# Score products over 128 rows instead of 68, and another order of casts, weights, look-ups and first tiles

### What is the reference?

```python
h = layer_norm(h, ln_in_g, ln_in_b)
for i in range(2):
    proj = h @ w_in[i]          # q, k, v, forget logits; latent q, kv, rotary key; two gates
    # A: forgetting attention
    decay = cumsum(log_sigmoid(f_logit + fox_f_bias[i]), axis=1)
    s = (q_f @ k_f.T) * 64 ** -0.5 + decay[:, None] - decay[None, :]   # causal, padding masked
    o_fox = softmax(s) @ v_f
    # B: latent attention, 64 plain and 32 rotary rows per head
    s = (q_m @ k_m.T) * 96 ** -0.5
    o_mla = softmax(s) @ v_m
    merged = sigmoid(g_fox) * (o_fox @ fox_w_o[i]) + sigmoid(g_mla) * (o_mla @ mla_w_o[i])
    h = layer_norm(ALPHA * h + merged @ w_out[i], ln1_g[i], ln1_b[i])
    # 16 experts, 2 per token, in one of 4 groups
    h = layer_norm(ALPHA * h + moe(h), ln2_g[i], ln2_b[i])
return h[:, 16:]
```

### What does the change do?

1. In the forgetting attention rows 68 to 127 of both inputs of a score product are filled with a second copy of the head's rows 0 to 59, and the query rows that occur twice are stored at half scale (0.0625 for 0.125). The contraction has 128 rows, and each product is the same sum.
2. In `phase1` the first three tiles are loaded before the weights; the rotary weights and the tiles of ones come in steps -2 and 8 of the loop.
3. In `attention` the casts of experts follow query groups 2 and 6 instead of 4 and 8.
4. In `phase3` only the first half of the branch projections is loaded ahead; the second half, the router's inputs, `wo` and the tiles of `h` follow in steps 1 to 6.
5. In `phase4` three look-ups are issued before the first fetch, then fetches and look-ups alternate.

```diff
+    C.c_qsc = k.dram_in("c_qsc", [128, 1])
...
+    k.dma(C.qsc[:], C.c_qsc, w=["qsc"])
...
 def phase1(k, l, ln_g, ln_b, make_load, Hout, hout_name):
-    k.dma(wv[:], win[:, :, OV:OV + 512], w=["wv"], cast=True)
-    k.dma(wcqf[:], win[:, :, OF:OF + 392], w=["wcqf"], cast=True)
-    k.dma(wckv[:], win[:, :, OCKV:OCKV + 256], w=["wckv"], cast=True)
-    k.pool("memset", wkr[:, :, 32:64], 0.0, w=["wkr"])
-    k.dma(wkr[:, :, 0:32], win[:, :, OKR:OKR + 32], w=["wkr"], cast=True)
-    for s_ in range(3):
-        k.pool("memset", vst[s_][:], 1.0, w=[("vst", s_)])
...
+    for i in range(3):
+        load(i % NX, i)
     load_ln_params(k, ln_g, ln_b)
+    k.dma(wv[:], win[:, :, OV:OV + 512], w=["wv"], cast=True)
+    k.dma(wcqf[:], win[:, :, OF:OF + 392], w=["wcqf"], cast=True)
+    k.dma(wckv[:], win[:, :, OCKV:OCKV + 256], w=["wckv"], cast=True)
+
+    def part_a():
+        for s_ in range(3):
+            k.pool("memset", vst[s_][:], 1.0, w=[("vst", s_)])
...
+        k.pool("memset", wkr[:, :, 32:64], 0.0, w=["wkr"])
+        k.dma(wkr[:, :, 0:32], win[:, :, OKR:OKR + 32], w=["wkr"], cast=True)
+
+    def part_b():
+        k.dve("tensor_scalar", out=wkr[:, :, 64:80], in0=wkr[:, :, 16:32], scalar1=-1.0, scalar2=None, op0=ALU.mult, r=["wkr"], w=["wkr"])
+        k.dve("tensor_copy", out=wkr[:, :, 80:96], in_=wkr[:, :, 0:16], r=["wkr"], w=["wkr"])
...
-        at(lambda i: load(i % NX, i), t + 7)
+        at(lambda i: load(i % NX, i) if i > 2 else None, t + 7)
+        if t == -2:
+            part_a()
+        if t == 8:
+            part_b()
...
-            k.act("activation", out=st_[:, 0:n], in_=C.bank[bk][:, 0:n], func=AF.Copy, scale=0.125, r=[("bank", bk)], w=[SG])
+            k.act("activation", out=st_[:, 0:n], in_=C.bank[bk][:, 0:n], func=AF.Copy, scale=C.qsc[:, 0:1], r=[("bank", bk), "qsc"], w=[SG])
...
 def attention(k, calls, l):
+                jobs.append((x, 2, qT[s_][68:128, :, a:b], q3[0:60, :, a:b], ["QF"], ("qT", (s_, x, 2))))
+                jobs.append((x, 3, kT[s_][68:128, :, a:b], k3[0:60, :, a:b], ["KF"], ("kT", (s_, x, 2))))
...
-        if gi in (4, 8):
-            e = 2 * hpg + (gi == 8)
+        if gi in (2, 6):
+            e = 2 * hpg + (gi == 6)
...
 def phase3(k, l, Hin, hin_name, Hout, hout_name):
-    for h_ in range(2):
+
+    def load_wo(h_):
         for (w_, src, wn) in ((wof, fwo, "wof"), (wom, mwo, "wom")):
             k.dma(w_[:, :, h_ * 512:(h_ + 1) * 512], src[:, :, h_ * 512:(h_ + 1) * 512], w=[(wn, 4 * h_ + c) for c in range(4)], cast=True)
-    k.dma(wo[:], C.w_out[l].rearrange("(kc p) c -> p kc c", p=128), w=["wo"], cast=True)
-    rt.load()
+
+    load_wo(0)
     for i in range(4):
         o_trans(i)
-    for i in range(NX):
-        load_h(i)
-    k.dma(C.gbc[:], bcast_row(C.ln1_g[l], D), w=["gbc"])
-    k.dma(C.bbc[:], bcast_row(C.ln1_b[l], D), w=["bbc"])
...
-        if st == 5:
+        if st == 1:
+            load_wo(1)
+            rt.load()
+            k.dma(C.gbc[:], bcast_row(C.ln1_g[l], D), w=["gbc"])
+            k.dma(C.bbc[:], bcast_row(C.ln1_b[l], D), w=["bbc"])
+        if st == 2:
+            k.dma(wo[:], C.w_out[l].rearrange("(kc p) c -> p kc c", p=128), w=["wo"], cast=True)
+        if 3 <= st < 3 + NX:
+            load_h(st - 3)
+        if st == 6:
             rt.begin()
...
 def phase4(k, l):
-    look(0)
-    fetch(0)
-    look(1)
-    fetch(1)
-    look(2)
-    fetch(2)
-    for t in range(3, 6):
+    for t in range(3):
         look(t)
+    for t in range(3):
+        fetch(t)
+        look(3 + t)
...
-    ATT = [(None, None, C.Vf, 68, 1.0, 0), (None, None, C.Vm, 96, 96 ** -0.5, 512)]
+    ATT = [(None, None, C.Vf, 128, 1.0, 0), (None, None, C.Vm, 96, 96 ** -0.5, 512)]
...
+    c["c_qsc"] = np.where(np.arange(128) % 64 < 60, 0.0625, 0.125).astype(np.float32)[:, None]
```

More of the change, by code:

```diff
@@ L357, in setup @@
     C.padcol = k.sb("padcol", [128, 1], F32)
+    C.qsc = k.sb("qsc", [128, 1], F32)
     C.rowm = k.sb("rowm", [128, NT, NE], F32)
@@ L565, in phase1 @@
     k.ph_off = max(k.ph_off, end_off)
+    for i in range(3):
+        load(i % NX, i)
     load_ln_params(k, ln_g, ln_b)
+    k.dma(wv[:], win[:, :, OV:OV + 512], w=["wv"], cast=True)
[4 more added lines that the diff above has]
+            k.pool("memset", vst[s_][:], 1.0, w=[("vst", s_)])
+        k.dve("tensor_scalar", out=vst[2][:], in0=vst[2][:], scalar1=C.padcol[:, 0:1], scalar2=None, op0=ALU.mult,
+              r=["padcol", ("vst", 2)], w=[("vst", 2)])
+        k.pool("memset", wkr[:, :, 32:64], 0.0, w=["wkr"])
[3 more added lines that the diff above has]
+        k.dve("tensor_copy", out=wkr[:, :, 80:96], in_=wkr[:, :, 0:16], r=["wkr"], w=["wkr"])
     def norm(i):
```

### What does the profiler show before the change?

How to read it: one execution, slowest core, us unless ns; L and a number is a source line. 1 busy time by engine, 2 the same in 40 slices (tenths; PEclk the granted TensorE clock), 3 DMA queues, 4 the chain that set the end, 5 groups by cost and what they waited for, 6 DMA issues and landing times.

```text
span 6180.0 us, 123407 instructions; the slowest of 8 cores (6130.2 to 6180.0 us)
## 1 busy us (share of the span) xinstructions
PE 4978.1 (81%) x39164; PEld 2779.7 (45%) x39164; DVE 2053.7 (33%) x4088; ACT 3294.6 (53%) x3962; POOL 1410.5 (23%) x1464
## 2 busy tenths in 40 slices
PE   5798999998879995677467899999888799847730
PEld 3444555544434443455233455555444344435520
DVE  5542100111114655232683401111111165543258
ACT  4535777789982331223353377777999433212221
POOL 3330000000002433343451200000000134343458
PEclk8796555589999997889698855555999899978965
DMA  6544212233323545887873422221432344369978
GB/s 177 145 130 86 48 31 41 58 63 61 71 46 99 90 110 101 264 307 255 246 248 108 126 42 52 46 56 35 85 66 41 81 92 111 79 171 310 332 267 272
DMA packets 400570, 780.17 MB, mean 126 GB/s; under 512 B 205989, under 2 KB 276517, under 8 KB 375040
## 3 DMA queue, kind: packets, MB, share of 16 engines
q1 hardware_dynamic: 308640, 509.74, 29.1%
q0 software_dynamic: 91296, 262.54, 17.5%
HBM read 602.82 MB, written 330.06 MB: 151 GB/s over the span
## 4 chain that ended last, share of the span: by engine, by line
PE 67%; DMA 12%; DVE 9%; issue 7%; ACT 2%; POOL 1%; another core or an unknown queue 1%; SPq 1%; DVEq 0%; POOLq 0%; ACTq 0%
PE psall L207 67%; DVE lnx L207 3%; DMA out<-lnx 2%; DMA wm_top<-WB,widx 2%; DVE lst L207 1%; DMA wm<-WB 1%; ACT pb L207 1%; DMA orow<-OR 1%; DMA wm_top<-WB 1%; DMA yb<-YG,yidx 1%; POOL lmv L207 1%; DMA wkr<-w_in 0%; DMA kT<-KFx 0%; DVE zr L207 0%
## 5 line engine op out<-in xcount | busy, mean ns | idle before, releaser
L207 ACT ACTIVATE pb<-psall 128x1024 bf16<-128x1024 f32 (+1 forms) x2256 | 2188.9, 1069 | 463.2 <-PE psall L207 426.6
L207 PE MATMUL psall<-qT,kT 68*128 68x512 bf16 (+6 forms) x4896 | 1852.7, 478 | 43.2 <-DMA vv<-Vf 25.8
L207 PEld LDWEIGHTS psall<-vv,pb 128*128 128x128 bf16 x17952 | 1086.4, 117 | 1083.7 <-issue 1042.9
L207 PE MATMUL psall<-vv,pb 128*128 128x65 bf16 x17952 | 1225.2, 220 | 83.8 <-DVE pb L207 16.5
L207 DVE TENSOR_TENSOR pb<-pb,cmask 128x256 bf16<-128x256 bf16 (+1 forms) x656 | 150.3, 263 | 2228.8 <-ACT pb L207 2227.3
L207 ACT ACTIVATE sg<-psall 128x512 bf16<-128x512 f32 (+1 forms) x288 | 160.0, 561 | 625.4 <-PE psall L207 501.4
L207 PEld LDWEIGHTS psall<-qT,kT 68*128 68x128 bf16 (+1 forms) x4896 | 405.0, 117 | 81.8 <-issue 68.5
L207 DVE TENSOR_TENSOR tt<-psall,sg 128x512 f32<-128x512 f32 (+1 forms) x288 | 182.9, 643 | 444.8 <-PE psall L207 287.9
L207 POOL TENSOR_TENSOR mT<-tt,tt 128x512 bf16<-128x512 f32 (+1 forms) x144 | 184.0, 1278 | 623.4 <-DVE tt L207 537.3
L207 PE MATMUL psall<-xT,wm 128*128 128x256 bf16 x1536 | 211.1, 305 | 116.6 <-DVE xT L207 43.3
L207 POOL DMA_DIRECT2D wgm_top<-w_in x16 | 9.1, 570 | 1271.4 <-DVE zr L207 1271.4
(11 more groups left out here) (205 smaller groups left out, 6124.3 us busy)
## 6 DMA issues: line engine op xcount, KB each, us to landing
YG<-ys SPq DMA_DIRECT2D x96, 1024.0 KB
Hs<-lnx SPq DMA_DIRECT2D x132, 512.0 KB
lnx<-Hs SPq DMA_DIRECT2D x131, 512.0 KB
WB<-w_moe POOLq DMA_DIRECT2D x32, 1536.0 KB
wm_top<-WB SPq DMA_DIRECT2D x16, 1536.0 KB
wm<-WB SPq DMA_DIRECT2D x16, 1536.0 KB
lnx<-x SPq DMA_DIRECT2D x33, 512.0 KB
orow<-OR SPq DMA_DIRECT2D x66, 256.0 KB
```

The lines of the kernel that those rows point to most:

```text
L207: ins = getattr(eng, o.meth)(*o.args, **kw)
```

### What were the times without the change?

| | value |
|---|---|
| median of 3 runs (lowest, highest) | 6226.75 us (6186.5, 6291.83) |
| profiled execution, its own time | 6181.5 us |
| its span, slowest core (all cores) | 6180.0 us (6130.2 to 6180.0) |
| PE busy | 4978.1 us (81%) |
| ACT busy | 3294.6 us (53%) |
| DVE busy | 2053.7 us (33%) |
| exponentials on ACT, 2256 | 2188.9 us, 1069 ns each |
| score products of all shapes on PE, 4896 | 1852.7 us, 478 ns each |
| chain that ended last | PE 67%, DMA 12%, DVE 9%, issue 7% |

### Did it help?

Faster: a run takes 7.9% less time than it did.

| | before | after |
|---|---|---|
| median of 4 runs each | 6259.29 us | 5790.56 us |
| lowest, highest | 6186.5, 6325.04 us | 5694.86, 5886.59 us |
| ratio, 95% interval | | 0.921 (0.902 to 0.940) |
| profiled execution | 6181.5 us | 5694.86 us |
| PE busy | 4978.1 us (81%) | 4422.8 us (78%) |

The kernel became 8% faster.

What follows compares the result with a forecast made beforehand. The forgetting attention was taken as bound by TensorE at half clock, the latent attention by ACT's exponentials. 6227 - 384 (attention) - 80 (borders) = 5763, stated as 5750 us because the fastest earlier runs lie 40 us under their median; range 5680 to 5850.

Steps and rivals of the forecast that it cites:

- That rows decide the clock: Forgetting attention: score products of 68 rows hold the clock at 0.50; with 128 rows the high level is expected.
- When the clock fell: Projections to attention: PE ran the projections at 0.97 to 1.0; the clock fell when score products of 68 rows began.
- The size, 384 us for the attention: Forgetting attention: a pair goes from 189 to about 141 us, 48 us saved on each of eight pairs, 384 us.
- the added loads hide: Forgetting attention: the added loads of rows cost no time, since the DMA engines are used to a quarter there.
- That exponentials bind afterwards: Forgetting attention with 128 rows: a pair becomes bound by ACT's exponentials, at about 141 us.
- The borders, 80 us: Reordering at stage borders, with look-ups: together about 90 us, half of which may turn into waits for weights; 80 counted.
- The start of layer 0: Start of the kernel: of the 30.8 us wait for the rotary weights, 20 us is gained.
- The expert cast and the merge weights: Before the merge: 24 us from the last expert casts, and 15 us in each layer from attention rows behind merge weights.
- The start of layer 1: Gathered expert rows wait 29.8 us behind the next layer's weights; 12 us of it is gained.
- the look-ups: Look-ups, counted with the border gains: they bring a few us.
- The price of the other side, 6150 us if the clock stays low: Something else holds the clock; attention stays at 189 us a pair, only borders gain: about 6150 us, within 2% (chance 0.06).

### Why was the prediction right?

The prediction said 5750 us, between 5680 and 5850, from 6227 us. The medians are 6259.29 us before and 5790.56 us after, and the ratio is 0.921. The main cause of the 8%: in the forgetting attention TensorE was granted half its clock while its score products had 68 rows, and the full one with 128. Over both layers that stage fell from 1524.2 to 1133.4 us, 390.8 of the 480.6 us that the mean span lost.

**That rows decide the clock: right.** The prediction argued from the trace of before alone. PE was busy 187.2 of 189 us in a head pair and still had a granted clock of 0.50, while the latent attention, alike but for 96 rows, had 0.99. Idle gaps could thus not be what kept the clock down. The switch is sharp. This is the kernel before around 1273 us, where the latent attention begins, in stretches of 10 us:

```profile
1265.00:1275.00 10.00, 10.00 (x88) 6.33 (x87) 1.32 (x6) 7.88 (x9) 0.00 (x0) 0.50 0.00 1
1275.00:1285.00 10.00, 7.71 (x73) 4.53 (x71) 4.22 (x20) 6.42 (x7) 0.52 (x1) 0.78 0.68 110
1285.00:1295.00 10.00, 8.66 (x107) 4.64 (x105) 2.27 (x9) 8.92 (x10) 0.00 (x0) 1.00 0.46 94
```

TensorE was busy all the time ahead of it at the 1.2 GHz level, and 10 us after the first products of 96 rows it had the 2.4 GHz level. With the 128 rows alone, in the old order of loads, the clock was 0.97 and a pair took 138 us; with the new order and 68 rows it stayed at 0.50 and 189 us; with the latent attention cut to 68 rows its clock was 0.50 as well and the kernel took 376 us more. With the added rows full of zeros the clock was 1.00, so it is not the values. The Trainium skill, "TensorE: Matmul & The Clock Gate", section "What's actually happening", says that the gate follows how busy the PE has been. By busy time alone this trace doesn't agree: 99% busy at 0.50 with 68 rows, 88% busy at 0.98 with 128. The measurement decides.

Three things stay open. Nothing between 68 and 96 rows was run. Every run changed the rows of both operands together, so it is not known whether those of the weight load or those of the multiplication count. And the value products (128 rows, 65 columns) were the same in all.

**When the clock fell: read wrongly.** The prediction had PE run the projections at 0.97 to 1.0 and the clock fall when score products of 68 rows began. The 0.97 is that of the last 170 us of the projections; the stretches before had 0.82 and 0.79. And the clock fell while TensorE stood idle in front of the attention, before any score product. The first row is of before, whose first score product began at 511.5 us; the others are of after, with 128 rows:

```profile
501.00:511.00 10.00, 0.00 (x0) 0.00 (x0) 0.68 (x2) 0.00 (x0) 0.59 (x1) 0.50 0.39 92
```

```profile
480.00:490.00 10.00, 0.00 (x0) 0.00 (x0) 0.68 (x2) 0.00 (x0) 0.59 (x1) 0.50 0.44 99
...
520.00:530.00 10.00, 9.02 (x115) 5.01 (x114) 2.27 (x9) 9.14 (x11) 0.54 (x1) 1.00 0.50 56
```

Both kernels lose the high level in that wait. With 128 rows it is back at 520 us, 6 us after the wait for the first keys ended; with 68 rows it stayed away for the 762 us of the stage. What the runs show is that products of 68 rows do not bring the high level back. Whether they would also end it is not shown: in every run they began at 0.50. The forecast did not hang on this.

**The size, 384 us for the attention: right, by two errors that nearly cancel, which is luck.** The prediction took 141 us for a pair at full clock; from the first exponential of a pair to that of the next it is 137 us (188.6 before). The 141 us came from a stretch that was cut without regard to where a pair ends. On the other side it held that the added loads hide. They do in the background but not in front of the first pair of each layer, where nothing hides them: the wait for the keys grew from 15.4 to 23.6 us in layer 0, and from 14.2 to 24.6 in layer 1.

```profile
510.08 15.41 DMA kT<-KFx
```

```profile
490.17 23.61 DMA kT<-KF
```

The first of these two rows of the chain of waits is of before, the second of after. With 51 us saved on a pair, eight pairs would have given some 410 us. The first pair of each layer gained 41 us only, and 391 us came out.

**That exponentials bind afterwards: not shown.** The prediction had ACT limit a pair once the clock was up. ACT is then busy 130 of 138 us, PE 122, so ACT is the fuller one and a pair can't fall below 130 us without shorter exponentials. But the chain of waits in that stretch runs through both, and mostly through PE, as its summary by line shows for a pair of before (first) and of after:

```profile
by line: PE psall L207 97.9%; issue 0.8%; ACT pb L207 0.5%; DVE zr L207 0.4%; DVE pb L207 0.2%; DVE ost L207 0.2%; DVEq L200 0.1%; DVEq L198 0.0%; ACTq L200 0.0%
```

```profile
by line: PE psall L207 76.2%; issue 12.4%; ACT pb L207 6.0%; DVE zr L207 2.2%; DVE ost L207 1.6%; DVE pb L207 0.9%; DVEq L200 0.3%; ACTq L200 0.2%; DVEq L198 0.2%
```

At half clock PE alone sets the time; at full clock PE and ACT hand on to each other, with 8 us in which ACT waits, most of it for PE. No run made either of them alone faster. The forecast of the size did not need it, as the time of a pair was read off the latent attention.

**The borders, 80 us: right in sum (90 us, some 10 of them not from the change), not in each part.** The prediction added up about 90 us, said that half of it might turn into waits for the weights that come later, and then took off only 10 without a reason; by its own caution it would have said 45. The start of layer 0 was put at 20 us; up to the first query and key products it gained 18, although the wait for rotary weights (30.8 us) only made room for one for projection weights (40.8 us). The expert cast and the merge weights were put at 24 and 30 us; end of attention and merge together gained 61. The start of layer 1 was put at 12 us and gained 5, for the gathers that used to wait 29.8 us now wait 37.5. For the look-ups a few us of gain were expected; the way from the merge to the first experts became 11 us longer in both layers together, and 14 us longer with the order changed alone; kernels with the old order differ by 8 us among themselves there. The experts themselves became 10 us shorter, for which nothing was forecast. Which of the reordered casts, look-ups and fetches does either was not tried. That the order is the smaller part is shown: measured beside the kernel before, it brought 105 us alone, 1.7%, and the rows alone 341 us, 5.5%.

**The price of the other side, 6150 us if the clock stays low: borne out.** The kernel with the new order and 68 rows is that case. It took 6107 us where the kernel before took 6212 us: 1.7% less, within 2% as was said, though more than the 77 us (1.2%) that 6150 us meant.

### What carries over to other kernels?

Look at the granted clock stage by stage beside PE's busy share: a stage that is 99% busy at 0.50 can look full and still have speed left. Here 187 us of TensorE time in a head pair became 122, and reordering alone found none of it. Compare the rows of its contraction with those of a stage at full clock; rows were free in time here (382 ns for 96, 383 ns for 128 at the same clock), so a short contraction can be tried filled up, with zeros if nothing better is at hand. Count what the filling loads in front of the first use, here 8 to 10 us a layer, and take the length of a unit of work from where it truly begins and ends.

### What did the runs show of the hardware that was not expected?

Zeros count. In 60 of 128 rows they brought the high level as well as a copy of live data did (clock 1.00 and 0.98, a pair in 138 us in both).

A high level lost in a wait need not come back. With 68 rows the clock stayed at 0.50 for the 762 us of the stage; with 128 rows it was back 6 us after the wait for the first keys had ended.

Less arithmetic can cost time. Leaving out 28 of 96 rows in 2448 products made the kernel 376 us slower.

An exponential looks slower where the kernel is faster: 1024 ns each at half clock, 1125 ns at full. At half clock 141 of them make 144.4 us of busy time, so that they don't overlap; at full clock 140 times 1125 ns is 157.5 us, of which the engine was busy 129.7, so that each overlaps the next by about 0.2 us. The mean of an instruction is then no measure of what the engine can deliver; busy time over count is (0.93 us). The Trainium skill, "ScalarE: Activation LUTs", section "What ACT_TABLE_LOAD costs", says that back-to-back ones overlap by about 93 ns; the overlap here is about twice that, and whether part of it is a wait inside the instruction no run here shows.
